# An attention and Fourier encoder block: scores of two groups issued together over six PSUM banks, sums in one bank, one bank for the background

## The diff under test

Scores go round a ring of three pairs of banks, and at every even group the scores of two groups are issued together, up to three groups ahead. The sums lie in one bank; at the end of a head pair DVE copies them to SBUF (`acs`), and the division reads the copy. One bank is left for the background; `make_plan` puts a new use of it at least one group behind the last matmul of the use before. To make room in SBUF the tiles `y1b` and `mtb` are single instead of double, and their load `yl` is moved in the list. Semaphore `pv` now counts groups and no longer key tiles.

```diff
-SIZES = (2, 2)
-S_BASE = (0, SIZES[0])
-ACC = sum(SIZES)
-BG = list(range(ACC + 2, 8))
+RING = 3
+ACC = 2 * RING
+BG = [ACC + 1]
...
@@ window
-    add(True, ("yl", C))
+    add(C in (0, NC_P), ("yl", C))
...
     add(True, ("fx", C, 3))
+    add(nxt and C + 1 != NC_P, ("yl", C + 1))
...
@@ make_plan
-        at = {}
+        at, now, busy = {}, lo + 3, -1
         for x in m:
-            at.setdefault(lo + 3 + int(c / tot * span), []).append(x)
+            now = max(now, lo + 3 + int(c / tot * span))
+            if x[0] in COST and (x[0] not in PARTS or x[-1] == 0) and now == busy:
+                now += 1
+            if x[0] in COST:
+                busy = now
+            at.setdefault(now, []).append(x)
             c += cost(x)
...
@@ pe, scores(i)
-                e.wait_ge(S["ex"], i - 1)
+                e.wait_ge(S["ex"], i - RING + 1)
...
@@ pe, values(i)
-                    if H >= 2:
-                        e.wait_ge(S["y"], H - 1)
...
+                if H:
+                    e.wait_ge(S["yc"], H)
...
@@ pe
-                while scored <= min(i + 2, NG - 1):
+                while i % 2 == 0 and scored <= min(i + 3, NG - 1):
                     scores(scored)
                     scored += 1
                 values(i)
...
@@ act
-                    e.wait_ge(S["pv"], UNIT_NO[GROUPS[i - 3][-1]] + 1)
-                e.activation(pT[i % 3][:, 0:512 * len(g)], bank(S_BASE[i % 2], len(g)), AF.Exp, scale=0.125).then_inc(S["ex"], 1)
+                    e.wait_ge(S["pv"], i - 2)
+                e.activation(pT[i % 3], bank(2 * (i % RING), 2), AF.Exp, scale=0.125).then_inc(S["ex"], 1)
...
@@ dve, finalize
-            a4 = bank(ACC + H % 2)[:, 0:260].rearrange("p (n d) -> p n d", d=65)
+            e.tensor_copy(acs, bank(ACC)[:, 0:260]).then_inc(S["yc"], 1)
+            e.wait_ge(S["yc"], H + 1)
+            a4 = acs.rearrange("p (n d) -> p n d", d=65)
...
-                    ins = e.scalar_tensor_tensor(yb2[:, t, c0:c0 + 64], acc(H, t, ab)[:, 0:64], rcp[:, t * 2 + ab:t * 2 + ab + 1],
-                                                 sga[C % 2][:, t, c0:c0 + 64], ALU.mult, ALU.mult)
+                ins = e.scalar_tensor_tensor(yb2[:, t, c0:c0 + 64], acs[:, 65 * j:65 * j + 64], rcp[:, j:j + 1],
+                                             sga[C % 2][:, t, c0:c0 + 64], ALU.mult, ALU.mult)
```

More of the change, by code:

```diff
@@ L104, in nkt @@
     return NP if C < NC_P else NS
-SIZES = (2, 2)
-S_BASE = (0, SIZES[0])
-ACC = sum(SIZES)
-BG = list(range(ACC + 2, 8))
[L112 to L118, removed]
+RING = 3
+ACC = 2 * RING
+BG = [ACC + 1]
+GROUPS = [[(C, hp, kt), (C, hp, kt + 1)] for C in range(NCH) for hp in range(4) for kt in range(0, nkt(C), 2)]
 NG = len(GROUPS)
 GROUP_OF = {u: i for i, g in enumerate(GROUPS) for u in g}
-UNIT_NO = {u: n for n, u in enumerate(UNITS)}
 PARTS = {"tr": 2, "kv": 4, "kg": 5, "u": 8, "u4": 8, "q": 8, "ga": 8, "gf": 8, "out": 8}
@@ L332, in make_plan @@
         c, span = 0.0, hi - lo - 6
-        at = {}
+        at, now, busy = {}, lo + 3, -1
         for x in m:
-            at.setdefault(lo + 3 + int(c / tot * span), []).append(x)
+            now = max(now, lo + 3 + int(c / tot * span))
[4 more added lines that the diff above has]
+            at.setdefault(now, []).append(x)
             c += cost(x)
+        assert now <= hi - 3, (C, now, hi)
         bg.append(at)
@@ L506, in build @@
              "ksq kss kms krs kn kr ktm kT qm qx qsq qss qms qrs qn qr qtm qT gam gc th gs gfm fxm xT fom fo "
-             "gtm gt zm z qk ex pv rc y ytm yTa om ra bn osq oss oms ors yo").split()
+             "gtm gt zm z qk ex pv rc y ytm yTa om ra bn osq oss oms ors yo yc").split()
     S = {n: st.enter_context(nc.semaphore(n)) for n in names}
-    for n, k in (("x_in", NX + NX_EARLY), ("stored", NX), ("hs", 3), ("hl", 1), ("rk_in", 2), ("rq_in", 2), ("yw", 2), ("yl", 2)):
+    for n, k in (("x_in", NX + NX_EARLY), ("stored", NX), ("hs", 3), ("hl", 1), ("rk_in", 2), ("rq_in", 2), ("yw", 2), ("yl", 1)):
         for i in range(k):
@@ L560, in build @@
     th = [get((512,), F32) for _ in range(2)]
-    pT = [get((512 * max(SIZES),), BF16) for _ in range(3)]
+    pT = [get((1024,), BF16) for _ in range(3)]
     yb2 = get((2, 512), BF16)
@@ L564, in build @@
     yTf = [get((4, 256), BF16) for _ in range(2)]
-    mtb = [get((2, 512), BF16) for _ in range(2)]
-    y1b = [get((2, 512), BF16) for _ in range(2)]
+    mtb = get((2, 512), BF16)
+    y1b = get((2, 512), BF16)
     xT = [get((512,), BF16) for _ in range(4)]
     rcp = get((4,), F32)
+    acs = get((260,), F32)
     ost = [get((16,), F32) for _ in range(2)]
@@ L575, in bank, with acc, piece @@
         return psum[:, 512 * i:512 * (i + n)]
[L577 to L582, removed]
+    def acc(j):
+        return bank(ACC)[:, 65 * j:65 * j + 65]
+    def piece(u, ab):
+        return 512 * ab + 256 * u
     def job(T):
@@ L606, in scores @@
             g = GROUPS[i]
-            if i < 2:
-                for b in range(S_BASE[i], S_BASE[i] + SIZES[i]):
+            if i < RING:
+                for b in (2 * i, 2 * i + 1):
                     if PRE_USE.get(b) is not None:
@@ L621, in scores @@
                 for ab in range(2):
-                    b, o = piece(i, n, ab, len(g))
-                    ins = e.matmul(bank(b)[:, o:o + 256], kT[jb][64 * ab:64 * ab + 64, kt * 128:(kt + 1) * 128],
+                    o = i % RING * 1024 + piece(n, ab)
+                    ins = e.matmul(psum[:, o:o + 256], kT[jb][64 * ab:64 * ab + 64, kt * 128:(kt + 1) * 128],
                                    qT[C % 2][64 * ab:64 * ab + 64, hp, :], start=True, stop=True)
@@ L629, in values @@
             g = GROUPS[i]
+            C, hp, k0 = g[0]
+            jb = 0 if C < NC_P else 1
+            H = 4 * C + hp
             e.wait_ge(S["ex"], i + 1)
[L631 to L636, removed]
-                    if H >= 2:
-                        e.wait_ge(S["y"], H - 1)
[L639 to L651, removed]
+            if H == 0:
+                e.wait_ge(S["vx"], g[-1][2] + 1)
+            if k0 == 0:
+                if H:
+                    e.wait_ge(S["yc"], H)
+                if hp == 0:
+                    if C:
+                        e.wait_ge(S["vx"], NP if jb == 0 else NT)
+                    e.wait_ge(S["vones"], jb + 1)
+                if H == 0 and PRE_USE.get(ACC) is not None:
+                    e.wait_ge(S[freed(PRE_USE[ACC])[0]], freed(PRE_USE[ACC])[1])
+            for n, (_, _, kt) in enumerate(g):
+                for j in range(4):
+                    t, ab = j // 2, j % 2
+                    o = piece(n, ab) + t * 128
+                    ins = e.matmul(acc(j), pT[i % 3][:, o:o + 128], vx[jb][:, kt, ab, :],
+                                   start=(kt == 0 and j == 0), stop=(kt == nkt(C) - 1), skip_group_check=True)
+            ins.then_inc(S["pv"], 1)
         e.wait_ge(S["consts_in"], CONSTS)
@@ L763, in pe @@
                 if g == 0:
-                    e.wait_ge(S["yl", C % 2], 32 * (C // 2 + 1))
+                    e.wait_ge(S["yl", 0], 32 * (C + 1))
                 ps = free(x)
                 for b in range(2):
-                    ins = e.matmul(ps, y1b[C % 2][:, b, g * 128:(g + 1) * 128], mtb[C % 2][:, b, :], start=(b == 0), stop=(b == 1))
+                    ins = e.matmul(ps, y1b[:, b, g * 128:(g + 1) * 128], mtb[:, b, :], start=(b == 0), stop=(b == 1))
                 ins.then_inc(S["fxm"], 1)
@@ L804, in act @@
                 i = x[1]
-                g = GROUPS[i]
                 e.wait_ge(S["qk"], i + 1)
                 if i >= 3:
-                    e.wait_ge(S["pv"], UNIT_NO[GROUPS[i - 3][-1]] + 1)
-                e.activation(pT[i % 3][:, 0:512 * len(g)], bank(S_BASE[i % 2], len(g)), AF.Exp, scale=0.125).then_inc(S["ex"], 1)
+                    e.wait_ge(S["pv"], i - 2)
+                e.activation(pT[i % 3], bank(2 * (i % RING), 2), AF.Exp, scale=0.125).then_inc(S["ex"], 1)
             elif k == "st" and x[1] < NP:
@@ L856, in finalize @@
             H = 4 * C + hp
-            e.wait_ge(S["pv"], UNIT_NO[C, hp, nkt(C) - 1] + 1)
+            e.wait_ge(S["pv"], GROUP_OF[C, hp, nkt(C) - 1] + 1)
             if H:
                 e.wait_ge(S["y"], H)
-            a4 = bank(ACC + H % 2)[:, 0:260].rearrange("p (n d) -> p n d", d=65)
+            e.tensor_copy(acs, bank(ACC)[:, 0:260]).then_inc(S["yc"], 1)
+            e.wait_ge(S["yc"], H + 1)
+            a4 = acs.rearrange("p (n d) -> p n d", d=65)
             e.reciprocal(rcp, a4[:, :, 64]).then_inc(S["rc"], 1)
@@ L866, in finalize @@
                     e.wait_ge(S["ytm"], 2 * C)
-            for t in range(2):
-                for ab in range(2):
-                    c0 = ab * 256 + hp * 64
-                    ins = e.scalar_tensor_tensor(yb2[:, t, c0:c0 + 64], acc(H, t, ab)[:, 0:64], rcp[:, t * 2 + ab:t * 2 + ab + 1],
-                                                 sga[C % 2][:, t, c0:c0 + 64], ALU.mult, ALU.mult)
```

(12 more changed lines are left out.)

## The computation

```python
h = _rmsnorm(x, ln_w)
proj = jnp.einsum("bsd,de->bse", h, w_in)
q, k, v, g_a, u_f, g_f = jnp.split(proj, SPLITS, axis=-1)
q = _apply_rope(_rmsnorm(q.reshape(B, S, 8, 64), q_norm), cos, sin)
k = _apply_rope(_rmsnorm(k.reshape(B, S, 2, 64), k_norm), cos, sin)
# attention, per head (4 query heads share one key/value head)
s = einsum("bqkgd,bskd->bkgqs", q, k) * 64 ** -0.5
p = jax.nn.softmax(s, axis=-1)
y_attn = einsum("bkgqs,bskd->bqkgd", p, v) * jax.nn.silu(g_a)
# Fourier mixing over the sequence and over 128 channels of a group
mixed = jnp.real(jnp.fft.fft2(u_f, axes=(1, 3), norm="ortho"))
y_four = (einsum("bsgc,gcd->bsgd", mixed, w_f) + b_f) * jax.nn.silu(g_f)
y = x + einsum("bse,ed->bsd", concatenate([y_attn, y_four]), w_out)
return _rmsnorm(y, final_norm)
```

## The kernel as it stood

| what | before |
|---|---|
| time, median of 2 runs | 2548.89 us (2521.0 and 2576.78) |
| profiled execution, its own time | 2516.34 us |
| its span, slowest core | 2514.8 us |
| PE busy (matmuls) | 2254.5 us, 90% |
| ScalarE (ACT) busy | 2106.0 us, 84% |
| VectorE (DVE) busy | 1167.5 us, 46% |
| exponentials, L809 | 2048 in the span, 391 from 1000 to 1500 us, 517 from 2000 to 2500 us |
| score matmuls, L623 | 8192 of 64x256, 278 ns mean |
| value matmuls, L649 | 16384 of 128x65, 197 ns mean |

### Profiler output for the unedited kernel

One profiled execution on the slowest core, in us unless ns is written; L12 is line 12 of the kernel. 1 busy time (PEld: TensorE's weight loads), 2 busy tenths in 40 slices (PEclk: granted clock), 3 DMA queues, 4 the chain that ended last, 5 costly groups with the idle time before them and its releaser, 6 DMA issues.

```text
span 2514.8 us, 83114 instructions; the slowest of 8 cores (2505.8 to 2514.8 us)
## 1 busy us (share of the span) xinstructions
PE 2254.5 (90%) x30224; PEld 1205.4 (48%) x30224; DVE 1167.5 (46%) x2872; ACT 2106.0 (84%) x2337; POOL 638.6 (25%) x1065
## 2 busy tenths in 40 slices
PE   4877899889999999998989999999999999999987
PEld 3544444444454445444544444454545454544443
DVE  3765566556665666566655651313222212222212
ACT  3546778878788878787878789999999999999996
POOL 2781333233413342233323330202010101010100
PEclk9998899999999999999999999999999999999998
DMA  9934122222222212222222211010010101010100
GB/s 275 302 118 153 61 81 82 72 82 65 65 67 79 82 56 67 75 78 73 65 64 76 70 39 36 24 31 31 24 45 10 45 10 45 11 45 11 44 2 35
DMA packets 81573, 169.44 MB, mean 67 GB/s; under 512 B 15776, under 2 KB 36000, under 8 KB 81184
## 3 DMA queue, kind: packets, MB, share of 16 engines
q1 hardware_dynamic: 81184, 164.12, 20.6%
HBM read 120.04 MB, written 44.04 MB: 65 GB/s over the span
## 4 chain that ended last, share of the span: by engine, by line
PE 42%; ACT 25%; POOL 11%; issue 10%; DVE 8%; DMA 2%; SPq 1%; ACTq 0%; DVEq 0%; POOLq 0%
ACT arena L809 24%; PE psum L623 14%; PE psum L649 14%; PE psum L794 4%; PE psum L757 3%; POOL arena L1102 2%; PE psum L699 2%; DVE arena L1001 2%; POOL arena L1096 1%; POOL arena L1099 1%; POOL arena L1097 1%; POOL arena L1101 1%; PE psum L732 1%; DMA hts<-arena 1%; PE psum L674 1%
## 5 line engine op out<-in xcount | busy, mean ns | idle before, releaser
L809 ACT ACTIVATE arena<-psum 128x1024 bf16<-128x1024 f32 x2048 | 1979.1, 1055 | 218.7 <-PE psum L623 171.1
L623 PE MATMUL psum<-arena 64*128 64x256 bf16 x8192 | 825.7, 278 | 88.3 <-ACT arena L809 82.7
L649 PE MATMUL psum<-arena 128*128 128x65 bf16 x16384 | 888.9, 197 | 1.2 <-ACT arena L809 0.7
L649 PEld LDWEIGHTS psum<-arena 128*128 128x128 bf16 x16384 | 636.4, 99 | 451.7 <-issue 451.4
L623 PEld LDWEIGHTS psum<-arena 64*128 64x128 bf16 x8192 | 258.0, 94 | 575.0 <-issue 553.5
L794 PE MATMUL psum<-arena 128*128 128x512 bf16 x768 | 248.9, 382 | 14.2 <-DVE arena L984 13.0
L1065 DVE TENSOR_TENSOR arena<-psum,arena 128x512 f32<-128x512 f32 x96 | 66.2, 690 | 319.2 <-PE psum L794 319.2
L1019 DVE COPY arena<-psum 128x512 f32<-128x512 f32 x96 | 66.2, 690 | 305.9 <-PE psum L757 244.1
L1148 POOL TENSOR_SCALAR arena<-arena 128x8 f32<-128x8 f32 x48 | 9.6, 200 | 654.2 <-DVE arena L994 652.7
L1096 POOL TENSOR_TENSOR arena<-arena 128x128 f32<-128x128 f32 (+1 forms) x96 | 60.8, 634 | 418.8 <-DVE arena L1001 321.0
L1126 POOL TENSOR_SCALAR arena<-arena 128x1 f32<-128x1 f32 x96 | 22.1, 231 | 527.4 <-DVE arena L913 489.5
(11 more groups left out here) (88 smaller groups left out, 2231.0 us busy)
## 6 DMA issues: line engine op xcount, KB each, us to landing
arena<-xs SPq DMA_DIRECT2D x80, 512.0 KB, 3.6
arena<-xp SPq DMA_DIRECT2D x64, 512.0 KB, 5.1
yp<-arena SPq DMA_DIRECT2D x32, 512.0 KB, 2.7
hts<-arena SPq DMA_DIRECT2D x48, 256.0 KB, 4.3
arena<-hts SPq DMA_DIRECT2D x24, 512.0 KB, 3.6
arena<-w_in SPq DMA_DIRECT2D x32, 256.0 KB, 8.0
yo<-arena SPq DMA_DIRECT2D x16, 512.0 KB, 2.7
arena<-mt SPq DMA_DIRECT2D x24, 256.0 KB, 4.5
```

The costliest lines, as they stand in the source:

```text
L623: ins = e.matmul(bank(b)[:, o:o + 256], kT[jb][64 * ab:64 * ab + 64, kt * 128:(kt + 1) * 128], qT[C % 2][64 * ab:64 * ab + 64, hp, :], sta ...
L649: ins = e.matmul(acc(H, t, ab), pT[i % 3][:, o:o + 128], vx[jb][:, kt, ab, :], start=(kt == 0 and t == 0 and ab == 0), stop=(kt == nkt(C) ...
L809: e.activation(pT[i % 3][:, 0:512 * len(g)], bank(S_BASE[i % 2], len(g)), AF.Exp, scale=0.125).then_inc(S["ex"], 1)
```

## A guess before measuring

PE was taken to bound the early chunks and ScalarE the late ones. 2516 - 100 (paired scores) - 20 (deeper ring) + 250 (one background bank) = 2646 us; with the excess halved 2585 us, range 2440 to 2690.

## On the chip

New time over old: 1.0826, so slower.

| | before | after |
|---|---|---|
| time, median | 2521.17 us (10 runs) | 2728.1 us (11 runs) |
| ratio, 95% interval | | 1.0826 (1.0803 to 1.0849), slower |
| profiled execution, its own time | 2516.34 us | 2740.34 us |
| span, slowest core | 2514.8 us | 2738.8 us |
| PE busy | 2254.5 us, 90% | 2271.4 us, 83% |

What follows compares the result with a forecast made beforehand.

Steps and rivals of the forecast that it cites:

- Halving the excess: Last step of the sum: many evictions find DVE already waiting, so the excess is halved, taking 2646 us to 2585 us.
- the copy of the sums: At the end of a head pair: the copy was to hide behind two groups of scores, with no time added.
- pairing: Early chunks: scores issued for two groups together save about 0.1 us of PE switching a group, 100 us over 1024 groups.
- the ring: Late chunks: deeper ring of score banks gives back part of ScalarE's 15 idle us in 500, some 20 us in all.
- the base time: Whole kernel before the change: the time from which the forecast's sum starts, taken as 2516 us.
- PE as the limit of the early chunks, ScalarE of the late ones: PE busy 459 us from 1000 to 1500 us, ScalarE busy 485 us from 2000 to 2500 us, each the limit there.
- One bank costs 250 us, all of it early: Early chunks: PE waits for the one background bank, 31 uses x 0.5 us x 16 chunks = 250 us added.
- Late, PE has room for such waits: Late chunks: waits for the one background bank were taken to add nothing.
- the exposed waits stay near 0.1 us a use: Strongest opposite case: DVE nearly always ready when the last background matmul ends, switching gain stands, time 2445 us.

## Afterwards

### Why the prediction was wrong in size

**The main cause.** The loss is PE waiting until DVE has emptied the only background bank. One bank in place of two, with the scores and sums left as they were, took 2750 us against 2521 us: +229 us, more than the whole change's +207. With nothing between many of the uses of that bank it took 2928 us, and with the uses spread further apart the changed kernel came down from 2728 to 2646 us. In the trace PE's waits for DVE in the early chunks went from 46.6 to 260.5 us. The Trainium skill, Perfetto Trace Analysis, section Matmuls, says that independent matmul groups "should rotate through different PSUM banks so the ACT/DVE evacuation of one overlaps the next group's matmuls". By that rule, the trace agrees: with one bank the 0.69 us eviction and its hand-overs stood open, 0.49 us on a handover behind scores and values and 0.85 us behind values alone.

**The size.** The forecast was 2585 us and the time 2728: 143 us too little. Halving the excess took off 61 us. The other 82 us are the copy of the sums (32), pairing (27), the ring (20), the base time (2516 for 2521, 5) and 19 us that no single part explains, less 21 us by which the one bank was priced too high. So without the halving the sum, 2646 us, was still too low.

**PE as the limit of the early chunks, ScalarE of the late ones: right.** All but some 5 of the 207 us arose before the last 1008 groups, which took 985 us before and 990 us after.

**One bank costs 250 us, all of it early: near in size, in part by luck.** I took 31 uses a chunk and 0.5 us more on each, and nothing late, because "Late, PE has room for such waits". The single change measured +229 us, but 195 of them early, 0.39 us a use, and 39 in the last 1008 groups. The room for such waits was there only with six score banks. Most of the price is bare eviction time: a handover read from the trace lost 0.49 us though DVE stood ready, 0.33 us of it as idle time. Late evictions add to it: the 381 waits for DVE of that kernel's early chunks average 0.49 us of idle time, and in 15 of them, where the eviction came behind the division, PE stood idle for 1.75 us each.

**"Because many evictions find DVE already waiting, I halve the excess": this step failed.** It moved the forecast from 2646 to 2585 us. DVE being ready does not hide an eviction: a handover that found it ready still lost 0.49 us behind scores and values, and 0.85 us behind values alone. The fallback that "the exposed waits stay near 0.1 us a use" rested on the same confusion; of that length are the waits with two banks (46.6 us in 496 uses), where the eviction lies behind a whole further use.

**The copy of the sums hides behind two groups of scores: missed.** With one bank of sums and the copy, and single Fourier tiles, and nothing else changed, the kernel took 2552 us, +32 us. The copy is queued on DVE behind other work, and 30 head pairs waited 0.6 us for it, 18.5 us in all. The other 13 us were not taken apart; the divisions that follow the copy became dearer too (last section).

**Issuing the scores of two groups together saves 100 us: right in kind, a quarter too large.** Without it the changed kernel was 73 us slower. At odd groups no scores are left to cover a handover; one such handover lost 0.85 us where one behind scores and values lost 0.49. How much of the missing 27 us this is was not measured.

**The deeper ring of score banks gives 20 us late: missed against the kernel before, but the ring is not idle.** ScalarE had 15 idle us in 500 us before and 13 after (500 - 487.37), and the late chunks are no faster. With the one background bank and only four score banks, though, the last 1008 groups took 1024 us, and with six score banks 997: the ring makes up for most of what the one bank costs late.

The measured parts add up: 2521 + 229 (one bank) + 32 (sums and tiles) - 73 (pairing) = 2709 us, 19 us short of 2728. About the same is missing between the kernel with scores one by one (2802 us by its ratio to the kernel before) and 2521 + 229 + 32 = 2782 us. Behind this small difference stand two larger ones that cancel in part, both estimates from the times ahead of the last groups and in them. Late, six score banks save some 35 us against the parts measured alone. Early, the kernel with scores one by one took 1800 us up to its last 1007 groups, some 50 us more than the kernel before with the two parts' losses added (1530 + 195 + 25). Its clock was lower as well, 0.944 to 0.952 against 0.960 to 0.965 with the one bank alone. No run separates the ring, the clock and the parts acting together here, so this cost stays open.

**The clock is a side matter.** In the profiled run of the changed kernel cores 4 to 7 were granted 0.923 to 0.931 and cores 0 to 3 0.946 to 0.956, and from 100 to 500 us core 7 ran at 0.78 and did 192 exponentials, core 3 at 0.93 and did 213. But core 3, at 0.956 over its span, still took 2709.6 us, and the kernel with one bank alone was slower than either at 0.960 to 0.965. The runs don't show why one die was granted less.

### What to carry to other kernels

Price a PSUM bank by how often it changes hands: eviction plus both hand-overs, minus the work that the in-order engine has in between. A reader that is ready takes none of that away, and one that is late adds to it. Look at each stage by itself: here the total of one change came out near its estimate although a sixth of it arose in a stage that was thought safe. A deeper ring brought nothing where it had nothing to make up for, and some 30 us where the engine ahead of it stopped more often; banks taken for it from the engine that is the limit (PE's background) cost more than that. When only one bank can be had, put more of other work between its uses and keep its eviction at the front of the reader's queue; the second half of this advice is drawn from the waits behind the division and was not tried.

### What the runs showed of the hardware that was not expected

**A stopped PE hides part of its wait.** In the kernel with one bank alone, PE was busy 423.45 us for 339 groups from 1000 to 1500 us, 1.249 us a group, against 459.03 us for 391 groups, 1.174 us a group, before, with nearly the same matmuls in a group (15.7 and 15.6). The ends of matmuls are modelled in the profile, and the last one before a stop is shown at its full length. The 0.16 us by which a wait's cost exceeded its idle time in the handover that was read (0.49 against 0.33 us), at 0.47 handovers a group (30 in 64), is 0.075 us, as large as the difference. Whoever adds up idle time alone counts such waits too low.

**Some divisions are slower from SBUF than from PSUM.** All lines below are the four products at the end of a head pair, by source line, first with the sums in PSUM (before), then in SBUF (after); durations are min/median/max in ns:

```profile
L870 DVE SCALAR_TENSOR_TENSOR arena<-psum,arena x384: 273/276/285, 206.6 to 2492.4; 128x64 bf16<-128x64 f32 x192
```

```profile
L869 DVE SCALAR_TENSOR_TENSOR arena<-arena x384: 271/279/833, 208.9 to 2713.6; 128x64 bf16<-128x64 f32 x192
```

With one operand in PSUM none of 384 took over 285 ns; with both in SBUF the median stayed and some took up to 833 ns. Of the 384, 30 took over 300 ns, and each of these overlapped with a GpSimd instruction; 34 others overlapped with one and stayed short. In the kernel before 85 overlapped with one and none was slow. The timeline of the changed kernel shows four of them in 1.92 us instead of some 0.86, with GpSimd at work beside them, and the gate's eviction L1018 behind them, for which PE then waited 2.50 us:

```profile
1050.36 1.92 DVE L869 SCALAR_TENSOR_TENSOR arena<-arena 128x64 bf16<-128x64 f32 x4
1050.57 0.74 POOL L1100 TENSOR_TENSOR arena<-arena 128x256 f32<-128x256 f32 x1
1051.26 0.74 POOL L1101 TENSOR_TENSOR arena<-arena 128x256 f32<-128x256 f32 x1
...
1052.20 0.68 DVE L1018 COPY arena<-psum 128x512 f32<-128x512 f32 x1
...
1053.03 1.44 PE L706 MATMUL psum<-arena 128*128 128x512 bf16 x3 [2.50 <-DVE arena L1018]
```

The Trainium skill, VectorE: DVE Perf Modes, section Two Vector instructions with no wait between them, speaks of a "second SBUF read interface, shared with GpSimd", which an instruction with two SBUF tensor inputs reads through. The counts above fit that, but not every overlap was slow, and no run here took GpSimd's work away.
